# Weight slots of 1024 columns in place of 2048, in a two-block transformer kernel on one core

## The chip, the cores and the metric

The kernel runs on one core of one Trainium2 chip. The metric is the device time of one execution in microseconds, as the median of the runs shown; the profile is one further execution.

## The reference

Two transformer blocks are applied to x, 512 rows (positions) of 1024, all in float32. Cut to its products with weights:

```python
h = rms_norm(x, norm_mix_pre);  proj = h @ w_in                    # GLA q k v r a, NSA q k v gates, merge gates
o_gla = gla_mixer(...)                                             # 4 heads, chunks of 64
o_nsa = nsa_mixer(...)                                             # compressed, selected and window attention
mixed = sigmoid(merge_gla) * (o_gla @ w_proj_gla) + sigmoid(merge_nsa) * (o_nsa @ w_proj_nsa)
x = x + rms_norm(mixed @ w_out)
h = rms_norm(x);  x = x + rms_norm((silu(h @ w_ffn_gate) * (h @ w_ffn_up)) @ w_ffn_down)      # width 2816
# second block: gated convolutions and stick-breaking attention, then
x = x + concat(y_a, y_b, y_c) @ w_out_2
h2 = rms_norm(x);  x = x + square(relu(h2 @ w_ff1)) @ w_ff2                                   # width 4096
return rms_norm(x)
```

## The kernel before

Every product with a weight is made of three matmuls of rounded parts: a float32 matrix is split into a high part (rounded to the fp32r format) and the rest, and high x high, high x low and low x high are added up in PSUM. Activations are split once per stage (h_hi and h_lo, f_hi and f_lo). Weights come as one stream from HBM, and each piece is split on the chip just before its use. This path is what the change is about:

- SyncE's queue (SP) issues the loads of the stream into `w_raw`, three buffers of 1024 columns (512 KB each). Load p+3 is issued when both parts of piece p are made (`split` in `sync_program`, L2171).
- ScalarE makes `w_hi` (L1190 to L1196): it waits for the raw piece to land and for the tile that frees the slot, then copies.
- VectorE makes `w_lo` (L1598), raw minus high. Of every five pieces the one whose number is divisible by five is GpSimd's (L2077) instead.
- TensorE runs the linear tiles (L904), 24 matmuls of 512 columns for 8 row blocks. A tile is either "column" (128 output columns, all 8 row blocks of weights, output transposed) or "row" (128 rows of x by 512 output columns; the weights of a half of the output are used by four tiles in turn). Two PSUM banks take turns for these tiles, and ScalarE or VectorE empties each.

The weights lie in chunks. `plan` (L80) cuts the stream into chunks of at most 2048 columns times row blocks and fixes their order. `w_hi` and `w_lo` have four slots (`NW`); chunk n goes to slot n mod 4, so it can be split only when chunk n - 4 is done. A full chunk is split as two parts of 1024. A column chunk of 256 columns serves two tiles. A chunk of the first FFN's up products holds only 128 columns (it fills half of its slot); a row chunk holds four row blocks, so that a down stage with 6 or 5 row blocks takes two slots for each half.

`Score` (L246) writes one list of steps at build time, and each engine runs through that list in order: a step that an engine has no part in is passed over, and an instruction that waits holds up all behind it on its engine. `chunks_done` notes the tile after which a chunk is done, and `bring` then appends every split that the slots allow, right behind that tile. At the end of w_out, of the first FFN and of w_out 2 (`turn_behind`, L313) only `BETWEEN` = 3 splits may go before the last norm and transposes; the others follow them. The stages in order: norm; GLA with its tiles interleaved; compression; attention (NSA), with eight merge gate tiles ("mix gate") at fixed steps; merge; w_out; FFN 1 (groups of 6, 6, 5 and 5 row blocks); second mixer; w_out 2; FFN 2 (groups of 6, 6, 5, 5, 5 and 5; up of a group, then down of the group before, in two halves of four tiles each). A mix gate tile is emptied on ScalarE by three steps (L1249, L1251, L1253) before ScalarE goes on to the splits behind it. In the attention VectorE takes the row maximum of a score bank at L1904, ScalarE the exponential at L1440. "hid" (L1826) is the hidden layer of the compression. In the down tiles of FFN 2 VectorE adds the bank to x (L1715), which empties it. At a stage's start TensorE waits for the newest signal of ScalarE and VectorE, whatever instruction gave it (`hold.end`, L611; for example `nsa_start`, L1022, and `merge_start`, L1088).

## Time and profile before

| | us |
|---|---|
| median of 3 runs | 1782.38 (1781.13 to 1783.23) |
| profiled execution | 1781.47 |
| its span | 1779.7 |
| TensorE busy | 1628.9 |
| VectorE busy | 742.7 |
| ScalarE busy | 637.9 |
| GpSimd busy | 142.8 |
| mean granted TensorE clock | 0.953 of full |

The span is the time from the first to the last instruction that the profile records. Busy time leaves out register, branch and semaphore instructions. PE is TensorE's matmuls, PEld its weight loads, DVE VectorE, ACT ScalarE, POOL GpSimd and SP the queue from which the loads are issued. Matmuls overlap, and their ends are modelled: a matmul of 512 columns is shown with a mean of about 0.4 us where the next one starts sooner. "Idle before" is the time in which an engine stood still ahead of an instruction, with the instruction that released it.

### The profile page before, as it was taken

What the parts mean: (1) busy time and instruction counts of PE and PEld (TensorE: products, weight loads), DVE (VectorE), ACT (ScalarE), POOL (GpSimd) and SP (SyncE); (2) the same over time, 40 slices, a digit from 0 to 9 for tenths busy, and PEclk for the clock granted to TensorE, in tenths of its full rate; (3) what the DMA queues carried; (4) which work ended last, traced back from release to release, by engine and by line L of the source; (5) the groups of instructions that cost most, each with busy time, mean ns of one, the idle gap of its engine ahead of it and who ended that gap; (6) DMA issues with size and microseconds to landing.
All of it is one profiled execution on the core that took longest, in us unless ns stands there. A gap on an engine that the chain in (4) does not pass through costs nothing.

```text
span 1779.7 us, 17584 instructions
## 1 busy us (share of the span) xinstructions
PE 1628.9 (92%) x6994; PEld 1246.7 (70%) x6994; DVE 742.7 (42%) x1250; ACT 637.9 (36%) x1168; POOL 142.8 (8%) x75
## 2 busy tenths in 40 slices
PE   4999978878898999799999999698999799999998
PEld 2787767655446877588888887576667687877886
DVE  3244531344443344422423235457854543343343
ACT  6223421244453334422222224524463532222222
POOL 1001111000001111011010010100000000000100
PEclk9999997889999999899999999798999899999999
DMA  4122241100001232222222221321100322223222
GB/s 163 62 71 95 71 137 56 48 24 24 12 1 56 87 110 80 92 90 91 96 94 95 95 78 65 119 95 48 48 24 24 107 83 83 83 89 107 89 67 76
DMA packets 38658, 135.01 MB, mean 76 GB/s; under 512 B 5152, under 2 KB 5536, under 8 KB 38320
## 3 DMA queue, kind: packets, MB, share of 16 engines
q1 hardware_dynamic: 38576, 133.88, 22.2%
q8 instruction: 56, 0.92, 0.2%
q14 instruction: 26, 0.21, 0.0%
HBM read 131.76 MB, written 2.10 MB: 75 GB/s over the span
## 4 chain that ended last, share of the span: by engine, by line
PE 83%; DVE 7%; ACT 6%; DMA 2%; issue 1%; POOL 0%; SPq 0%; DVEq 0%; ACTq 0%
PE bank L904 70%; PE bank L1084 2%; DVE w_lo L1598 2%; PE bank L1069 2%; ACT w_hi L1195 2%; PE bank L1128 1%; DMA w_raw<-in_wstream 1%; DVE h_lo L1625 1%; PE bank L1078 1%; PE bank L1116 1%; PE bank L1142 1%; ACT junk L1203 1%; PE bank L1005 1%; ACT h_hi L1237 1%; PE bank L977 1%
## 5 line engine op out<-in xcount | busy, mean ns | idle before, releaser
L904 PE MATMUL bank<-h_hi,w_hi 128*128 128x512 f32 (+1 forms) x1080 | 443.3, 410 | 11.4 <-issue 6.5
L904 PE MATMUL bank<-h_hi,w_lo 128*128 128x512 f32 (+1 forms) x1080 | 437.5, 405 | 0.0
L904 PE MATMUL bank<-h_lo,w_hi 128*128 128x512 f32 (+1 forms) x1080 | 436.6, 404 | 0.0
L1598 DVE TENSOR_TENSOR w_lo<-w_raw,w_hi 128x1024 fp32r<-128x1024 f32 (+2 forms) x191 | 251.7, 1342 | 320.5 <-ACT w_hi L1195 320.5
L1195 ACT ACTIVATE w_hi<-w_raw 128x1024 fp32r<-128x1024 f32 (+3 forms) x239 | 234.1, 1020 | 308.5 <-PE bank L904 259.1
L904 PEld LDWEIGHTS bank<-h_hi,w_hi 128*128 128x128 f32 (+1 forms) x1080 | 209.4, 194 | 70.0 <-issue 13.3
L904 PEld LDWEIGHTS bank<-h_lo,w_hi 128*128 128x128 f32 (+1 forms) x1080 | 208.3, 193 | 52.7 <-issue 0.8
L904 PEld LDWEIGHTS bank<-h_hi,w_lo 128*128 128x128 f32 (+1 forms) x1080 | 209.0, 194 | 50.4 <-issue 0.8
L2077 POOL TENSOR_TENSOR w_lo<-w_raw,w_hi 128x1024 fp32r<-128x1024 f32 (+2 forms) x48 | 116.7, 2432 | 1428.3 <-ACT w_hi L1195 1428.3
L904 PE MATMUL bank<-w_hi,f_hi 128*128 128x512 f32 x432 | 172.3, 399 | 4.8 <-DVE x L1715 4.8
L904 PE MATMUL bank<-w_lo,f_hi 128*128 128x512 f32 x432 | 171.8, 398 | 0.0
L904 PE MATMUL bank<-w_hi,f_lo 128*128 128x512 f32 x432 | 170.5, 395 | 0.0
L904 PE MATMUL bank<-w_hi,h_hi 128*128 128x512 f32 (+1 forms) x256 | 98.9, 386 | 5.1 <-ACT h_hi L1483 5.1
L904 PEld LDWEIGHTS bank<-w_hi,f_hi 128*128 128x128 f32 x432 | 81.7, 189 | 25.1 <-DVE x L1715 6.1
L904 PE MATMUL bank<-w_lo,h_hi 128*128 128x512 f32 (+1 forms) x256 | 99.2, 388 | 0.0
L904 PE MATMUL bank<-w_hi,h_lo 128*128 128x512 f32 (+1 forms) x256 | 98.3, 384 | 0.0
L904 PEld LDWEIGHTS bank<-w_hi,f_lo 128*128 128x128 f32 x432 | 81.7, 189 | 20.1
L904 PEld LDWEIGHTS bank<-w_lo,f_hi 128*128 128x128 f32 x432 | 81.5, 189 | 20.0
L1715 DVE TENSOR_TENSOR x<-x,bank 128x512 f32<-128x512 f32 x48 | 32.7, 686 | 95.9 <-PE bank L904 95.7
L1069 PE MATMUL bank<-nsa_k,nsa_q 64*128 64x128 f32 (+3 forms) x128 | 50.8, 499 | 20.2 <-DVE nsa_stats L1904 20.0
L904 PEld LDWEIGHTS bank<-w_hi,h_hi 128*128 128x128 f32 x256 | 48.6, 190 | 17.7 <-issue 7.7
L904 PEld LDWEIGHTS bank<-w_hi,h_lo 128*128 128x128 f32 x256 | 48.5, 190 | 10.6
(263 smaller groups left out, 1644.2 us busy)
## 6 DMA issues: line engine op xcount, KB each, us to landing
w_raw<-in_wstream SPq DMA_DIRECT2D x224, 512.0 KB, 4.0
w_raw<-in_wstream SPq DMA_DIRECT2D x12, 256.0 KB, 2.7
x<-in_x SPq DMA_DIRECT2D x4, 512.0 KB, 7.3
w_k<-in_w_k SPq DMA_DIRECT2D x1, 2048.0 KB, 9.9
w_v<-in_w_v SPq DMA_DIRECT2D x1, 2048.0 KB, 8.7
x<-in_x SPq DMA_DIRECT2D x1, 2048.0 KB, 7.6
out<-acc SPq DMA_DIRECT2D x8, 256.0 KB, 2.0
con<-in_constants SPq DMA_DIRECT2D x1, 777.0 KB, 4.4
```

The lines of the kernel that those rows point to most:

```text
L904: m = e.matmul(o, still, moving, start=(k == 0 and j == 0), stop=(k == t.nk - 1 and j == 2))
L977: m = e.matmul(bank[:, CHUNK * n:CHUNK * (n + 1)], states[:, n - 1, P * j:P * j + P], qkd[:, 0, CHUNK * n:CHUNK * (n + 1)], start=False, s ...
L1005: m = e.matmul(bank[:, 0:NCMP], w1_of[x][:, l, :], windows[:, l, :], start=(l == 0), stop=(l == CL - 1))
L1069: e.matmul(bank[:, 0:width], nsa_q[rows, j, P * i:P * i + P], nsa_k[rows, br, 0:width], start=True, stop=True).then_inc(*nsa_tensor.now((" ...
L1078: m = e.transpose(bank[:, P * j:P * j + P], pr[:, j, P * kb:P * kb + P], ident)
L1084: e.matmul(banks[bank_of["nsa o", i, g]][0:DH, :], nsa_v[:, kb, vs], probs_t[:, turned_keys(i, br, g, kb) % 3, :], start=False, stop=(br = ...
L1116: m = e.matmul(bank[:, col:col + WIDTHS[j]], k2[r:r + DH, f % 3, P * j:P * j + P], q2[r:r + DH, f % 3, P * j:S], start=(c == 0), stop=Fals ...
L1128: e.matmul(bank[:, c:c0 + WIDTHS[j]], (upper_r if i == j else ones_r)[:, :], src[:, h % 2, START_OF[i]:START_OF[i] + WIDTHS[i]], start=Fal ...
L1195: e.activation(w_hi[:, n % NW, a:b], w_raw[:, p % NRAW, 0:b - a], ACT.Copy).then_inc(*hi_split.now(("w hi", p)))
L1598: e.tensor_tensor(w_lo[:, n % NW, a:b], w_raw[:, p % NRAW, 0:b - a], hi.bitcast(F32), ALU.subtract).then_inc(*lo_split.now(("w lo", p)))
L1715: e.tensor_tensor(into, into, bank[:, :], ALU.add).then_inc(*done)
L2077: e.tensor_tensor(w_lo[:, n % NW, a:b], w_raw[:, p % NRAW, 0:b - a], hi.bitcast(F32), ALU.subtract).then_inc(*lo_split_gpsimd.now(("w lo", ...
```

## The change

Chunks have at most 1024 columns times row blocks, and a chunk is one part: one load, one w_hi, one w_lo. There are eight slots. `bring` gives the next chunk the slot that has been free longest, and the list remembers the slot of each chunk and the tile that freed it. The order of the stream is no longer that of `plan`, but that in which tiles ask for chunks (`next_chunk` takes the first chunk left of its layer), and the stream in HBM is laid out in that order. A column chunk serves one tile (two with 4 row blocks, in "proj nsa"); a row chunk of 512 columns holds two row blocks, one of 280 columns ("nsa rows") three. GpSimd waits in addition for its own last GLA instruction before it clears v4 (at the compression's start). SBUF space for w_hi and w_lo stays the same. The diff, cut to its core:

```diff
@@ -54,8 +54,7 @@
 _w2 = dict(ab=256, ac=256, ah=256, glu=512, q=512, k=512, v=512)
 OFF2 = dict(zip(_w2, np.cumsum([0] + list(_w2.values()))[:-1].tolist()))
-CH = 2048
-HALF = CH // 2
+CH = 1024
 def cols(start, n):
...
@@ -89,8 +88,9 @@
     def by_row(layer, w, c, row0, nk):
-        for a in range(0, nk, 4):
-            out.append((layer, w, row0 + a * P, min(4, nk - a), c))
+        rows = CH // len(c)
+        for a in range(0, nk, rows):
+            out.append((layer, w, row0 + a * P, min(rows, nk - a), c))
     o = OFF1
     by_column("gla a", "w_in", cols(o["ga"], 16))
...
@@ -224,17 +224,9 @@
     width: int
-CHUNKS = plan()
-PARTS = []
-for _n, (_, _, _, _nk, _c) in enumerate(CHUNKS):
-    _size = _nk * len(_c)
-    for _a in range(0, _size, HALF):
-        PARTS.append((_n, _a, min(_size, _a + HALF), P * sum(nk * len(c) for _, _, _, nk, c in CHUNKS[:_n])))
-FIRST_PART = {}
-for _p, _part in enumerate(PARTS):
-    FIRST_PART.setdefault(_part[0], _p)
-NW, NRAW = 4, 3
+NW, NRAW = 8, 3
+ALL = 10 ** 6
 WIDTHS = [S - P * j for j in range(TT)]
 UNITS = [[(2, 0), (3, WIDTHS[2])], [(1, 0)], [(0, 0)]]
...
@@ -248,26 +240,29 @@
     def __init__(self):
         self.steps, self.tiles = [], []
-        self.used = self.split = 0
-        self.chunk_done = {}
+        self.left = {}
+        for chunk in catalogue():
+            self.left.setdefault(chunk[0], []).append(chunk)
+        self.total = sum(len(chunks) for chunks in self.left.values())
+        self.chunks, self.split = [], 0
+        self.slot_of, self.freed_by = {}, {}
+        self.slots = [(slot, None) for slot in range(NW)]
         self.write()
     def add(self, *step):
         self.steps.append(step)
-    def bring(self, most=len(PARTS)):
-        end = min(len(PARTS), self.split + most)
-        while self.split < end:
-            n = PARTS[self.split][0]
-            if n >= NW and n - NW not in self.chunk_done:
-                return
+    def bring(self, most=ALL):
+        end = min(self.total, self.split + most)
+        while self.split < end and self.slots:
+            self.slot_of[self.split], self.freed_by[self.split] = self.slots.pop(0)
             self.add("split", self.split)
             self.split += 1
     def next_chunk(self, layer):
-        n, self.used = self.used, self.used + 1
-        assert CHUNKS[n][0] == layer, (CHUNKS[n][0], layer)
-        return n
+        self.chunks.append(self.left[layer].pop(0))
+        return len(self.chunks) - 1
     def tile(self, *args):
         t = Tile(len(self.tiles), *args)
...
@@ -275,16 +270,15 @@
         self.add("tile", t)
         return t
-    def chunks_done(self, chunks, t, most=len(PARTS)):
-        for n in chunks:
-            self.chunk_done[n] = t.n
+    def chunks_done(self, chunks, t, most=ALL):
+        self.slots += [(self.slot_of[n], t.n) for n in chunks]
         self.bring(most)
     def columns(self, layer, use, n_tiles, f0=0, nk=KD, width=P):
         f = 0
         while f < n_tiles:
             n = self.next_chunk(layer)
-            here = len(CHUNKS[n][4]) // width
+            here = len(self.chunks[n][4]) // width
             for at in range(here):
                 t = self.tile(layer, (*use, f0 + f), "column", [n], at, nk, width)
                 if at == here - 1:
...
@@ -299,11 +293,15 @@
             order.sort(key=lambda step: step[1])
         for n, i in order:
             if n not in held:
-                held[n] = [self.next_chunk(layer) for _ in range((nk + 3) // 4)]
-            t = self.tile(layer, (*use, n, i), "row", held[n], i, nk, len(CHUNKS[held[n][0]][4]))
+                k = 0
+                held[n] = []
+                while k < nk:
+                    held[n].append(self.next_chunk(layer))
+                    k += self.chunks[held[n][-1]][3]
+            t = self.tile(layer, (*use, n, i), "row", held[n], i, nk, len(self.chunks[held[n][0]][4]))
             yield t
             if i == TT - 1:
-                self.chunks_done(held[n], t, 0 if tile_by_tile and n != halves[-1] else len(PARTS))
+                self.chunks_done(held[n], t, 0 if tile_by_tile and n != halves[-1] else ALL)
     def finish(self, *gens):
         for g in gens:
...
@@ -590,7 +588,18 @@
         self.add("ffn start", 2)
         self.ffn(2, FFN2_GROUPS, 1, lambda i: self.add("store", i))
         self.add("end")
-        assert self.used == len(CHUNKS)
+        assert len(self.chunks) == self.total
+SCORE = Score()
+CHUNKS = SCORE.chunks
+SIZES = [nk * len(c) for _, _, _, nk, c in CHUNKS]
+STARTS = [P * sum(SIZES[:n]) for n in range(len(CHUNKS))]
+def plan():
+    return CHUNKS
...
@@ -809,10 +817,8 @@
         def weights(n):
             nk, c = CHUNKS[n][3], CHUNKS[n][4]
-            return [w[:, n % NW, 0:nk * len(c)].rearrange("p (k c) -> p k c", k=nk) for w in (w_hi, w_lo)]
-        def part_of(n, k):
-            return FIRST_PART[n] + k * len(CHUNKS[n][4]) // HALF
+            slot = score.slot_of[n]
+            return [w[:, slot, 0:nk * len(c)].rearrange("p (k c) -> p k c", k=nk) for w in (w_hi, w_lo)]
         def ffn_of(layer):
             return (FFN1_GROUPS, FFN2_GROUPS)[layer - 1]
...
@@ -886,10 +892,10 @@
                 bank = next_bank("linear", ("tile", t.n))
                 for k in range(t.nk):
                     a_hi, a_lo = operands(t, k)
-                    chunk = t.chunks[0] if t.by == "column" else t.chunks[k // 4]
-                    w_k = k if t.by == "column" else k % 4
-                    hold.wait_ge(*at("w hi", part_of(chunk, w_k)))
-                    hold.wait_ge(*at("w lo", part_of(chunk, w_k)))
+                    rows = CHUNKS[t.chunks[0]][3]
+                    chunk, w_k = t.chunks[k // rows], k % rows
+                    hold.wait_ge(*at("w hi", chunk))
+                    hold.wait_ge(*at("w lo", chunk))
                     hi, lo = weights(chunk)
                     if t.by == "column":
                         ws = slice(t.at * t.width, (t.at + 1) * t.width)
...
@@ -1187,13 +1193,13 @@
                 e.activation(block_r[:, :], C("block"), ACT.Copy).then_inc(*norm_scalar.now(("consts r",)))
                 hold.wait_ge(*at("vec"))
-            def split(p):
-                n, a, b, _ = PARTS[p]
-                hold.wait_ge(*at("raw", p))
-                if n >= NW:
-                    hold.wait_ge(*at("tile", score.chunk_done[n - NW]))
-                e.activation(w_hi[:, n % NW, a:b], w_raw[:, p % NRAW, 0:b - a],
-                             ACT.Copy).then_inc(*hi_split.now(("w hi", p)))
+            def split(n):
+                size = SIZES[n]
+                hold.wait_ge(*at("raw", n))
+                if score.freed_by[n] is not None:
+                    hold.wait_ge(*at("tile", score.freed_by[n]))
+                e.activation(w_hi[:, score.slot_of[n], 0:size], w_raw[:, n % NRAW, 0:size],
+                             ACT.Copy).then_inc(*hi_split.now(("w hi", n)))
             junk_done = [(None, 0)]
...
@@ -2068,14 +2073,13 @@
             def start():
                 hold.wait_ge(*at("con"))
-            def split(p):
-                n, a, b, _ = PARTS[p]
-                if p % 5:
+            def split(n):
+                slot, size = score.slot_of[n], SIZES[n]
+                if n % 5:
                     return
-                hi = w_hi[:, n % NW, a:b]
-                hold.wait_ge(*at("w hi", p))
-                e.tensor_tensor(w_lo[:, n % NW, a:b], w_raw[:, p % NRAW, 0:b - a], hi.bitcast(F32),
-                                ALU.subtract).then_inc(*lo_split_gpsimd.now(("w lo", p)))
+                hold.wait_ge(*at("w hi", n))
+                e.tensor_tensor(w_lo[:, slot, 0:size], w_raw[:, n % NRAW, 0:size], w_hi[:, slot, 0:size].bitcast(F32),
+                                ALU.subtract).then_inc(*lo_split_gpsimd.now(("w lo", n)))
             def gla_start():
                 hold.wait_ge(*at("end", "in", "tensor"))
...
@@ -2103,6 +2107,7 @@
                 hold.wait_ge(*at("end", "gla", "tensor"))
                 hold.wait_ge(*at("end", "gla", "scalar"))
                 hold.wait_ge(*at("end", "gla", "vector"))
+                hold.wait_ge(*at("end", "gla", "gpsimd"))
                 e.memset(v4[:, :, :], 0.0).then_inc(*set_gpsimd.now(("v4 zero",)))
             def nsa_start():
...
@@ -2152,27 +2157,25 @@
-            def load_part(p):
-                if p < len(PARTS):
-                    n, a, b, offset = PARTS[p]
-                    size = CHUNKS[n][3] * len(CHUNKS[n][4])
-                    src = wstream[offset:offset + P * size].rearrange("(p n) -> p n", p=P)
-                    e.dma_start(w_raw[:, p % NRAW, 0:b - a], src[:, a:b]).then_inc(
-                        *raw_landed[p % NRAW].now(("raw", p)))
+            def load_chunk(n):
+                size = SIZES[n]
+                e.dma_start(w_raw[:, n % NRAW, 0:size],
+                            wstream[STARTS[n]:STARTS[n] + P * size].rearrange("(p n) -> p n", p=P)).then_inc(
+                    *raw_landed[n % NRAW].now(("raw", n)))
             def start():
                 e.dma_start(con[:, :], consts).then_inc(*con_landed.now(("con",)))
                 e.dma_start(vec[:, :], vectors).then_inc(*vec_landed.now(("vec",)))
                 for i in range(TT):
                     e.dma_start(x0[:, i, :], x_rows[:, i, :]).then_inc(*x_landed[i].now(("x", i)))
-                for p in range(NRAW):
-                    load_part(p)
-            def split(p):
-                if p + NRAW < len(PARTS):
-                    hold.wait_ge(*at("w hi", p))
-                    hold.wait_ge(*at("w lo", p))
-                    load_part(p + NRAW)
+                for n in range(NRAW):
+                    load_chunk(n)
+            def split(n):
+                if n + NRAW < len(CHUNKS):
+                    hold.wait_ge(*at("w hi", n))
+                    hold.wait_ge(*at("w lo", n))
+                    load_chunk(n + NRAW)
             def ends(stage):
                 hold.wait_ge(*at("end", stage, "tensor"))
```

## Rows read from the trace of the kernel before

**Rows 1.** The page, part 1: busy us, share of the span, instructions.
```profile
PE 1628.9 (92%) x6994; PEld 1246.7 (70%) x6994; DVE 742.7 (42%) x1250; ACT 637.9 (36%) x1168; POOL 142.8 (8%) x75
```

**Rows 2.** Timeline of TensorE, second FFN: start us, us, instruction [idle before <- releaser].
```profile
1501.09 0.50 PE L904 MATMUL bank<-w_hi,f_hi 128*128 128x512 f32 x1 [1.00 <-DVE x L1715]
...
1564.41 0.51 PE L904 MATMUL bank<-w_hi,f_hi 128*128 128x512 f32 x1 [1.34 <-DVE x L1715]
...
1624.63 0.80 PE L904 MATMUL bank<-w_hi,f_hi 128*128 128x512 f32 x1 [2.46 <-DVE x L1715]
```

**Rows 3.** Chain that ended last, second FFN: start us, us, what, count.
```profile
1491.79 1.07 ACT w_hi L1195
...
1494.18 3.92 DMA w_raw<-in_wstream
...
1499.21 1.23 DVE w_lo L1598
...
1624.63 148.85 PE bank L904 x630
```

**Rows 4.** Timeline of TensorE, GLA stage.
```profile
155.93 0.50 PE L904 MATMUL bank<-h_hi,w_hi 128*128 128x512 f32 x1 [1.59 <-ACT kc_vc L1299]
```

**Rows 5.** Timeline of TensorE, GpSimd and VectorE at three stage starts.
```profile
335.27 0.39 PE L1036 MATMUL bank<-kc_t,nsa_q 64*128 64x31 f32 x1 [4.16 <-DVE w_lo L1598]
...
546.04 2.34 POOL L2077 TENSOR_TENSOR w_lo<-w_raw,w_hi 128x1024 fp32r<-128x1024 f32 x1 [174.84 <-ACT w_hi L1195]
...
546.95 2.52 DVE L1598 TENSOR_TENSOR w_lo<-w_raw,w_hi 128x1024 fp32r<-128x1024 f32 x1 [7.63 <-ACT w_hi L1195]
...
549.57 0.77 PE L904 MATMUL bank<-h_hi,w_hi 128*128 128x512 f32 x1 [6.50 <-issue]
...
668.12 0.77 PE L904 MATMUL bank<-w_hi,h_hi 128*128 128x512 f32 x1 [5.06 <-ACT h_hi L1483]
```

**Rows 6.** Timeline of TensorE, attention, behind the gate tiles.
```profile
372.55 0.58 PE L1069 MATMUL bank<-nsa_k,nsa_q 64*128 64x128 f32 x1 [4.84 <-DVE nsa_stats L1904]
...
416.70 0.79 PE L1069 MATMUL bank<-nsa_k,nsa_q 64*128 64x256 f32 x1 [3.61 <-DVE nsa_stats L1904]
...
471.93 0.59 PE L1069 MATMUL bank<-nsa_k,nsa_q 64*128 64x384 f32 x1 [2.19 <-DVE nsa_stats L1904]
```

**Rows 7.** Windows: us, busy (x) of PE, PEld, DVE, ACT, POOL, then PEclk, DMA, GB/s.
```profile
155.90:161.50 5.60, 5.57 (x17) 4.45 (x18) 5.53 (x5) 3.84 (x7) 3.30 (x1) 0.70 0.53 187
...
549.50:555.10 5.60, 5.53 (x18) 4.48 (x19) 4.35 (x3) 4.28 (x8) 4.80 (x4) 0.74 0.56 182
...
668.10:673.70 5.60, 5.58 (x17) 4.47 (x18) 5.44 (x4) 1.22 (x3) 4.89 (x3) 0.66 0.32 106
...
1213.50:1219.10 5.60, 5.60 (x16) 4.42 (x16) 5.39 (x11) 1.54 (x3) 0.00 (x0) 0.59 0.00 0
...
1624.60:1630.20 5.60, 5.57 (x18) 4.49 (x19) 0.97 (x2) 0.00 (x0) 0.00 (x0) 0.73 0.28 94
```

**Rows 8.** Timeline of GpSimd, the fourth such half of the second FFN.
```profile
1682.83 2.41 POOL L2077 TENSOR_TENSOR w_lo<-w_raw,w_hi 128x1024 fp32r<-128x1024 f32 x1 [20.61 <-ACT w_hi L1195]
```

**Rows 9.** Timeline of VectorE, compression, the same step for k and for v.
```profile
292.28 2.31 DVE L1826 TENSOR_SCALAR hid<-hid 128x31 f32<-128x31 f32 x1
...
320.63 0.17 DVE L1826 TENSOR_SCALAR hid<-hid 128x31 f32<-128x31 f32 x1
```

**Rows 10.** Chain that ended last, end of w_out and end of the second mixer.
```profile
723.30 2.36 DVE w_lo L1598 x2
...
1334.27 1.78 issue
```

**Rows 11.** Timeline of VectorE and TensorE, second mixer.
```profile
1188.26 0.74 DVE L1980 SCALAR_TENSOR_TENSOR cat<-gb,con,cat 128x512 f32<-128x512 f32 x1
...
1203.61 2.84 DVE L1980 SCALAR_TENSOR_TENSOR cat<-gb,con,cat 128x512 f32<-128x512 f32 x1
...
1210.07 0.58 PE L1128 MATMUL bank<-sp_hi,upper_r 128*128 128x256 f32 x1 [6.85 <-DVE sp_lo L2031]
```

20 lines of the change are left out of this document (9 added, 11 removed).

## The prediction

> **What bounds the kernel now.** I read the page first: TensorE is busy 1628.9 of 1779.7 us, 92% [rows 1], and the chain that ended last closes with 630 matmuls of the linear tiles in a row, 0.236 us each [rows 3]. The linear work can't shrink by this change: the same matmuls run before and after. So I looked for where TensorE stands still, going through its own instructions in order of time and keeping each whose "idle before" is over 0.4 us. All idle together is 1779.7 - 1628.9 = 150.8 us, and the question is which of it ends with a weight split (a w_hi copy on ScalarE, L1195, and a w_lo subtraction on VectorE, L1598, or on GpSimd, L2077). Four kinds do.
>
> (a) In the second FFN three idles sit in the middle of a "down" stage, where nothing but weights is being fetched [rows 2]. The chain of waits through the first of them shows why [rows 3]: when the first half of the down tiles is done, two slots of 2048 come free and four parts are split at once. Three raw parts are there; the fourth has to be reloaded (3.92 us) before its w_hi and w_lo, and VectorE's queue is in order, so the addition that empties the next tile's bank (L1715) stands behind that w_lo. (b) After the four "nsa rows" tiles everything that they had blocked is split in one burst of eight, with the same reloads in it; TensorE waits 1.59 us and then runs below full clock [rows 4]. (c) At stage starts TensorE waits for the newest signal of the other engines, and that is a pair of splits put there just before: 4.16 us at the start of the attention, 6.50 us at the merge, 5.06 us at w_out [rows 5]. (d) Inside the attention, a pair of splits after each second gate tile holds VectorE back from the score maximum (L1904) [rows 6].
>
> **The change part by part.** With one tile's columns per slot, each column tile frees one slot and brings one split, where two tiles freed one and brought two. A half of a down stage with 6 or 5 row blocks holds 3 slots of 8, where it held 2 of 4. As all eight slots are always full and each freed one is refilled at once, the place and the number of every split follow by counting: numbers 0 to 7 at the start, then one per column tile, four at the end of a half with 8 row blocks, three with 5 or 6, three after the narrow "nsa rows" tiles. That gives 238 splits for 239, the same matmuls and bytes; a raw part stays 512 KB, so DMA and split durations stay. A number divisible by five is GpSimd's. All loads stay in SP's queue, in the order of the splits.
>
> 1. FFN 2. At the end of a half exactly three splits are due, and three raw parts are there, so no reload stands before L1715. Three w_hi at 1.07 and the last w_lo at 1.23 end 4.4 to 5 us after the half; L1715 ends 0.7 later, before the 7.0 us (two tiles of 15 matmuls at 0.236) at which TensorE wants the bank. Gone: 1.00 + 1.34 + 2.46 [rows 2], and after the third the granted clock, 0.73 for 5.6 us, a mixture of 1.2 and 2.4 GHz: 5.6 x 0.27 = 1.5 us [rows 7]. Sum 6.3. A check in the same trace: at the fourth such place the fourth part went to GpSimd [rows 8]; VectorE was not held, and TensorE shows no idle. Bounds: 4 to 8 less.
> 2. GLA. The rows hold three slots of eight, the other five go round, so the burst is gone: 1.59 [rows 4] and 5.6 x 0.30 = 1.7 of clock [rows 7]: 3.3. Bounds 0 to 5.
> 3. Compression. VectorE's first step on "hid" takes 2.31 us where GpSimd subtracts beside it, 0.17 in its second round [rows 9]. After the change the only split there is number 39, VectorE's: 2.1 less of the wait for hid. Bounds 0 to 3.
> 4. Stage starts. Attention start: one split (43) for two, one w_lo less, 1.2 [rows 5]. Merge start: one (51, VectorE's) for two; now the pair is w_hi twice, and a w_lo of 2.52 beside GpSimd's 2.34 [rows 5]; one pair less: 549.5 becomes 545.0 + 1.1 + 1.2 = 547.3, 2.2 less. w_out: one w_hi less ahead of h_hi, 1.0. Sum 4.4. Bounds 1 to 7.
> 5. Attention, on the other side. Of the eight gate tiles four are followed by splits now: the idles after them are 4.84 (a pair, one GpSimd's), 3.61 (a pair on VectorE), 2.19 (a single, VectorE's), and the merge's. Afterwards each is followed by one: 44, 45 (GpSimd), 46, 47, 48, 49, 50 (GpSimd), 51. The single one's row, 2.19, is the price of a new VectorE split behind ScalarE's three sigmoid steps, and there are three (44, 46, 48): +6.6. The GpSimd one (50) holds only ScalarE, 1.07: +1.0. The 4.84 [rows 6] loses VectorE's w_lo, of the kind that took 2.52 beside GpSimd, and half of a ScalarE pair, 1.07, not all of it on the path: -3.0; the 3.61 becomes a 2.19: -1.4. The single one stays. Sum +3.2. The trace shows no split at the other four tiles, so I bound it: nothing per new split at one end, at the other the whole way, 1.9 for the sigmoids, 1.07 and 1.23, 4.2 each, thus -4 to +10; 2.19 is taken since it is the same operation after the same kind of tile.
> 6. Ends of stages. Before the last transposes at most three splits may go. At the end of w_out the slots allow two now (2.36 of w_lo in the chain) and will allow three, all VectorE's (72 to 74): +1.2 [rows 10]. After FFN 1 three and three, no change. After w_out 2 three and three, but the first (170) is GpSimd's. Beside GpSimd's 2.34 a w_lo took 2.52 for 1.23 [rows 3, 5]: 1.2 more for the second, none for the first, and the last ends about 1.2 later: +1.2. Sum +2.4, bounds 0 to 4.
>  The Trainium skill, "SBUF — State Buffer", section "SBUF: two separate sides", says that VectorE operations with two SBUF inputs and GpSimd operations take a shared port as an exclusive lock. By that rule this place, where the share of VectorE looks lighter, is slower, not faster. The 2.52 us agrees: it ends 1.1 us after GpSimd's operation does. Without the rule one would put -1.1 there.
> 7. Second mixer. After the fourth qk tile a pair (one GpSimd's) becomes one VectorE split (159): the convolution step beside GpSimd takes 2.84 for 0.74, 2.1 of the 6.85 wait that follows [rows 11]. The last pair before w_out 2 loses GpSimd's part, under which VectorE's two L2022 steps hold a wait of 1.78 us [rows 10]: -1.5. Pairs at the other fill tiles cause no idle over 0.4, so single ones elsewhere are put at 1.1 together. Sum -2.5, bounds -5 to +4.
>  FFN 1 already has one part per tile, and the first stage splits the same three before its last turn: 0. The added GpSimd wait at the compression's start costs nothing: GpSimd's own earlier work ends long before TensorE's.
>
> Sum: -6.3 - 3.3 - 2.1 - 4.4 + 3.2 + 2.4 - 2.5 = -13.0. The profiled execution took 1781.47 (its span is 1779.7, 1.8 around it), 0.9 under the median 1782.38. 1781.47 - 13.0 = 1768.5; on the median 1769.4.
>
> **The rivals.**
> R1, slower: the single splits cost more than the pairs. In latency-bound stretches the fixed part of the delay is that VectorE stands behind w_hi, which stands behind the tile's own ScalarE steps; halving the pair does not halve that. With 4.2 us and 1.5 of clock at the three new VectorE places (17.1), nothing won at the 4.84 and 3.61, and 2.19 at five new places in the second mixer (11.0): +28.1 for the +0.7 of items 5 and 7. -13.7 + 28.1 = +14.4: 1796.8. It decides from 13.7 / 8 = 1.7 us per new place on. For: 2.19 is over that. Against: the second mixer's pairs show no idle. Chance 0.1.
> R2, the stalls don't go: the third raw part is late too, because a GpSimd subtraction (2.4) holds its reload, and items 1 and 2 stay. -13.0 + 9.6 = -3.4: 1779.0, hardly to be told from no change. For: NRAW stays three. Against: in the chain only the fourth part waits for a landing (3.92) [rows 3]; between two halves lie four tiles, 14 us. Chance 0.14.
> R3, faster: shorter idles keep the clock up. The granted clock is 0.74, 0.66 and 0.59 in the 5.6 us behind the waits that end at 549, 668 and 1210 [rows 7]; items 4 and 7 shorten just these. Full clock there gives 5.6 x (0.26 + 0.34 + 0.41) = 5.7 more, and item 5 at nothing 3.2 more: 1760.5. Against: the waits only shorten, to 4.3, 4.1 and 4.8, and the clock fell after 2.46 as well [rows 2, 7]. Chance 0.14.
>  The Trainium skill, "TensorE: Matmul & The Clock Gate", section "What's actually happening", says that throttled is the default state and activity releases it. The rows agree; by it the sign of R3 is right only where the idle really goes away, as in items 1 and 2.
>
> **How the numbers follow.** Forecast 0.6, R1 0.1, R2 0.14, R3 0.14, anything else 0.02. The forecast's own range is 1763 to 1778. The range reaches past R3 by item 6's lower bound, to 1758, and, past R2, to the nearer half of the way to R1, 1783. About 0.2% (3.6 us) is what a measurement of this kernel can tell from no change: faster than 1778.8 are the forecast, R3 and a third of R2 and of R1's milder forms, 0.78; within it most of R2, 0.13; slower 0.09.
>
> **What would show it.** Right: no idle before L904 from VectorE's x L1715 in FFN 2, no wait of w_hi for a reload inside the down halves; the burst behind the nsa rows gone; 547 for 549.5 in the merge's start relative to its last gate tile; new idles of about 2 us before L1069 after the first, third and fifth gate tile. Wrong: idles of 4 us there, a late raw part in FFN 2, or new low-clock stretches in attention.

## Result, and the profile after

The changed kernel takes 1791.05 us (median of 4, 1789.63 to 1793.69), beside 1782.81 for the kernel before in the same set: a ratio of 1.0050, with an interval of 1.0032 to 1.0067. It is slower by 8.2 us, where the prediction has it faster by 13. The profiled execution took 1790.11 (span 1788.3, 8.6 more than before).

Parts 1 and 2 of the page of the changed kernel:

```profile
span 1788.3 us, 17591 instructions
...
PE 1644.1 (92%) x6994; PEld 1255.9 (70%) x6994; DVE 730.5 (41%) x1249; ACT 639.4 (36%) x1167; POOL 138.7 (8%) x75
...
PEclk9999997878899999899999999798999899999999
```

TensorE executes the same 6994 instructions as in [rows 1], and is busy 15.2 us longer (1644.1 for 1628.9). It stands still for 144.2 us, 6.6 less than before. So the idle time did shrink, and the loss is in how long the same matmuls take. The mean granted clock is 0.946 for 0.953.

The windows by stage, both kernels, cut at the same matmuls (GLA, compression, attention, merge, w_out, FFN 1 to w_out 2, FFN 2). Columns: length, PE busy (instructions), PEld, DVE, ACT, POOL, PEclk, DMA share, GB/s. Before:

```profile
48.72:267.40 218.68, 204.51 (x1007) 163.41 (x1007) 85.46 (x112) 70.48 (x111) 24.74 (x13) 0.97 0.25 85
267.40:343.34 75.94, 62.40 (x300) 52.29 (x300) 19.25 (x38) 13.71 (x23) 6.12 (x4) 0.77 0.17 60
343.34:549.57 206.23, 178.20 (x675) 100.73 (x673) 86.04 (x313) 95.19 (x224) 4.69 (x2) 0.91 0.04 13
549.57:668.12 118.55, 113.49 (x480) 91.27 (x481) 50.06 (x46) 42.89 (x59) 18.70 (x10) 0.98 0.29 97
668.12:732.01 63.89, 51.33 (x225) 41.45 (x225) 28.75 (x60) 32.61 (x96) 4.88 (x3) 0.87 0.19 67
732.01:1405.49 673.48, 634.40 (x2696) 493.12 (x2697) 302.23 (x456) 244.04 (x429) 48.63 (x22) 0.96 0.23 77
1405.49:1779.66 374.17, 363.16 (x1536) 290.80 (x1536) 151.80 (x183) 108.92 (x157) 30.55 (x13) 0.99 0.26 89
```

After:

```profile
49.99:272.39 222.40, 207.47 (x1007) 165.34 (x1007) 84.53 (x111) 70.96 (x110) 22.72 (x13) 0.96 0.24 81
272.39:345.56 73.17, 62.92 (x300) 52.91 (x300) 18.17 (x38) 13.72 (x23) 5.18 (x4) 0.78 0.17 62
345.56:563.99 218.43, 189.43 (x675) 106.49 (x673) 86.29 (x314) 96.35 (x225) 4.71 (x2) 0.86 0.05 17
563.99:682.42 118.43, 114.50 (x480) 92.02 (x481) 43.65 (x45) 42.15 (x58) 18.18 (x10) 0.98 0.26 90
682.42:748.56 66.14, 52.44 (x225) 42.23 (x225) 29.89 (x61) 33.78 (x97) 4.86 (x3) 0.86 0.20 71
748.56:1420.19 671.63, 633.77 (x2696) 492.70 (x2697) 299.78 (x455) 243.69 (x428) 47.35 (x22) 0.97 0.23 76
1420.19:1788.30 368.11, 361.91 (x1536) 290.63 (x1536) 149.05 (x183) 108.62 (x157) 31.14 (x13) 0.99 0.26 90
```

With the 1.3 us by which the GLA's first tile starts later (49.99 for 48.72), by stage:

| stretch | predicted | measured |
|---|---|---|
| before the GLA's first v tile | 0 | +1.3 |
| GLA | -3.3 | +3.7 |
| compression, with the attention's start | -3.3 | -2.8 |
| attention, with the merge's start | +1.0 | +12.2 |
| merge, with w_out's start | -1.0 | -0.1 |
| w_out and its end | +1.2 | +2.3 |
| FFN 1, second mixer, w_out 2 | -1.3 | -1.9 |
| FFN 2 | -6.3 | -6.1 |
| sum | -13.0 | +8.6 |

The attention row carries the result. Its length less its busy time is 28.0 us of idle before and 29.0 after, only 1.0 more, but TensorE is busy 11.2 us longer for the same 675 instructions, at a granted clock of 0.86 for 0.91.

TensorE's timeline of the changed kernel, the waits that the prediction priced or should have:

```profile
48.94 0.69 PE L944 MATMUL bank<-a_low,w_alpha 16*128 16x512 f32 x1 [2.75 <-DMA w_alpha<-in_gla_w_alpha]
...
231.91 0.80 PE L969 MATMUL bank<-v_gla,kd_rows 64*128 64x256 f32 x2 [3.10 <-ACT kd_rows L1392]
...
251.81 0.32 PE L983 MATMUL bank<-qkd,states 128*128 128x64 f32 x1 [1.55 <-DVE states L1795]
...
298.82 0.42 PE L1021 MATMUL bank<-hid,w 128*128 128x31 f32 x1 [4.15 <-DVE hid L1835]
...
337.49 0.39 PE L1042 MATMUL bank<-kc_t,nsa_q 64*128 64x31 f32 x1 [3.03 <-DVE w_lo L1603]
...
360.22 0.48 PE L1075 MATMUL bank<-nsa_k,nsa_q 64*128 64x128 f32 x2 [1.56 <-DVE nsa_stats L1909]
...
380.93 0.58 PE L1075 MATMUL bank<-nsa_k,nsa_q 64*128 64x128 f32 x1 [4.26 <-DVE nsa_stats L1909]
...
401.96 0.79 PE L1075 MATMUL bank<-nsa_k,nsa_q 64*128 64x256 f32 x1 [3.93 <-DVE nsa_stats L1909]
...
425.01 0.48 PE L1075 MATMUL bank<-nsa_k,nsa_q 64*128 64x256 f32 x1 [2.48 <-DVE nsa_stats L1909]
...
453.23 1.00 PE L1075 MATMUL bank<-nsa_k,nsa_q 64*128 64x384 f32 x1 [3.21 <-DVE nsa_stats L1909]
...
563.99 0.77 PE L910 MATMUL bank<-h_hi,w_hi 128*128 128x512 f32 x1 [4.31 <-DVE w_lo L1603]
...
745.80 0.45 PE L935 MATMUL bank<-con,acc_mix 128*128 128x128 f32 x1 [12.89 <-ACT acc_mix L1230]
...
1224.70 0.58 PE L1134 MATMUL bank<-sp_hi,upper_r 128*128 128x256 f32 x1 [4.76 <-DVE sp_lo L2036]
```

The waits at the starts of stages are as priced: 3.03 for 4.16 and 4.31 for 6.50 of [rows 5]. So is the second mixer, 4.76 for 6.85 of [rows 11]. In the attention 4.84 became 4.26 and 3.61 became 2.48 [rows 6], and 3.93 and 3.21 stand where no split stood before. The 1.56 behind the first gate tile follows another wait of 1.70 us.

Behind the shorter waits at the merge's and w_out's start the granted clock is lower than in [rows 7], 0.53 for 0.74 and 0.50 for 0.66 in the same 5.6 us:

```profile
563.92:569.52 5.60, 5.54 (x14) 4.39 (x15) 4.40 (x3) 4.22 (x8) 4.85 (x4) 0.53 0.29 94
682.40:688.00 5.60, 5.58 (x13) 4.44 (x14) 5.43 (x4) 1.41 (x3) 4.88 (x3) 0.50 0.20 79
```

That is 5.6 x 0.21 = 1.2 us and 5.6 x 0.16 = 0.9 us, an estimate from these rows, of the 2.2 and 1.1 us that the waits gave.

### The profile page after: what moved, and what is told of

Its sections match the earlier page's. It is cut to its first block, busy times and chain, and to the rows that moved or that the text cites. A ratio compares the mean times of both kernels' runs of the same rounds, so it can differ in the third digit from the quotient of the medians.

```text
span 1788.3 us, 17591 instructions
## 1 busy us (share of the span) xinstructions
PE 1644.1 (92%) x6994; PEld 1255.9 (70%) x6994; DVE 730.5 (41%) x1249; ACT 639.4 (36%) x1167; POOL 138.7 (8%) x75
## 4 chain that ended last, share of the span: by engine, by line
PE 87%; DVE 6%; ACT 5%; DMA 1%; issue 1%; SPq 0%; DVEq 0%; ACTq 0%
PE bank L910 73%; PE bank L1090 2%; PE bank L1075 2%; DVE w_lo L1603 2%; PE bank L1134 1%; PE bank L1122 1%; ACT w_hi L1201 1%; DVE h_lo L1630 1%; PE bank L1148 1%; PE bank L1084 1%; PE bank L1011 1%; ACT junk L1209 1%; PE bank L983 1%; PE bank L1063 1%; ACT h_hi L1243 1%
## 5 line engine op out<-in xcount | busy, mean ns | idle before, releaser
L1603 DVE TENSOR_TENSOR w_lo<-w_raw,w_hi 128x1024 fp32r<-128x1024 f32 (+2 forms) x190 | 245.4, 1304 | 331.2 <-ACT w_hi L1201 331.0
L1201 ACT ACTIVATE w_hi<-w_raw 128x1024 fp32r<-128x1024 f32 (+3 forms) x238 | 238.0, 1024 | 319.8 <-PE bank L910 296.5
L2081 POOL TENSOR_TENSOR w_lo<-w_raw,w_hi 128x1024 fp32r<-128x1024 f32 (+2 forms) x48 | 112.8, 2350 | 1409.6 <-ACT w_hi L1201 1409.6
L1075 PEld LDWEIGHTS bank<-nsa_k,nsa_q 64*128 64x128 f32 x128 | 22.6, 213 | 49.8 <-DVE nsa_stats L1909 31.6
```

The source lines that it names most:

```text
L1075: e.matmul(bank[:, 0:width], nsa_q[rows, j, P * i:P * i + P], nsa_k[rows, br, 0:width], start=True, stop=True).then_inc(*nsa_tensor.now((" ...
L1201: e.activation(w_hi[:, score.slot_of[n], 0:size], w_raw[:, n % NRAW, 0:size], ACT.Copy).then_inc(*hi_split.now(("w hi", n)))
L1603: e.tensor_tensor(w_lo[:, slot, 0:size], w_raw[:, n % NRAW, 0:size], w_hi[:, slot, 0:size].bitcast(F32), ALU.subtract).then_inc(*lo_split. ...
L2081: e.tensor_tensor(w_lo[:, slot, 0:size], w_raw[:, n % NRAW, 0:size], w_hi[:, slot, 0:size].bitcast(F32), ALU.subtract).then_inc(*lo_split_ ...
```

## The experiments

Beside the times I give the attention's length, from its first gate tile to the merge's start. Each time is a median with its ratio to the kernel before in the same set, whose own median was 1781.63 to 1782.81 us; each length comes from the one profiled execution.

**Undo parts of it.** Pairs behind even gate tiles only, in the attention (and, in the second kernel, behind every second column tile everywhere), cut to its core:

```diff
-                    self.chunks_done([n], t)
+                    self.chunks_done([n], t, 0 if pairs and f % 2 == 0 else ALL)
```

> The changed kernel, but the splits behind the eight gate tiles of the attention go in pairs again, behind tiles 2, 4, 6 and 8; slots and stream stay. Theory A (the loss is the place of the splits: a split at a gate tile that had none makes a new wait, and behind it the clock is low): the attention, first gate tile to merge start, takes 206 us for 218.4, its granted clock goes from 0.86 to 0.91, the whole 12 us less, 1779. Theory B (the loss of granted clock in the attention has nothing to do with where the splits lie, but comes from the stages before it being slower or from the run): 218 us stay, 1791. Theory C (only the waits themselves): TensorE's idle there was 28.0 before and is 29.0 now, so 1 us at most, 1790.

Measured: 1784.58 us, 1.0012 [0.9996, 1.0028]; attention 212.9.

> The changed kernel, with splits in pairs behind every second column tile in all stages; eight slots and 1024 columns stay, so what is left of the change is the freeing of each slot by itself at the row stages. Theory A: the losses in attention (12 us) and in late GLA (4.5 us between 222 and 253) go, the gains in the second FFN (6) stay, the gains of one split less at stage starts (about 4) go: 1778 to 1781. Theory B (smaller slots are themselves the loss, by more waits and signals): near 1791.

Measured: 1788.73 us, 1.0032 [1.0021, 1.0043]; attention 214.4 (in an execution of 1783.61, among the fastest of the twelve). Both stayed short of the first theory's 1779 and 1778 to 1781. Pairs in the attention give back about half of its loss. Pairs in all stages gave less in the whole time, 1788.73 for 1784.58.

The next kernel makes seven splits ahead of the GLA's start and the eighth behind it:

```diff
-        self.bring()
-
+        self.bring(4)
         self.add("gla start")
+        self.bring()
```

> The changed kernel, but seven splits before the GLA start and the eighth behind it, as before. Theory A (the load of w_alpha is issued when ScalarE's newest signal of the first stage is there, and with eight splits that is one reload later): TensorE's wait for w_alpha falls from 2.75 to 0.9 us and the low clock behind it (1.6 us) goes: 1791.0 - 3.4 = 1787.6. Rival: the 2.75 is scatter of the load's landing: no change.

Measured: 1787.06 us, 1.0027 [1.0017, 1.0037]; attention 218.6. The wait for w_alpha is 0.45 us in its trace, for 2.75, and the GLA's v tiles start at 48.15, for 49.99 in the changed kernel. SyncE, which issues that load, waits for ScalarE's newest signal, and that is the eighth split.

**FFN 2 alone, with four slots.**

```diff
-                self.chunks_done(held[n], t, 0 if tile_by_tile and n != halves[-1] else len(PARTS))
+                self.chunks_done(held[n], t, 0 if tile_by_tile and n != halves[-1] else
+                                 3 if layer == "down 2" and n == 0 else len(PARTS))
```

> The kernel before, with at most three splits after the first half of each down stage of the second FFN, the fourth after the second half. Theory: the three waits behind L1715 (1.00, 1.34, 2.46) and the low clock after the third go with no change of slots: second FFN 368 for 374.2 us, 1782.4 - 6.2 = 1776.4. Rival (it takes the eight slots, which hold two spare chunks): the next up stage then lacks weights and waits, 1782 or more.

Measured: 1775.54 us, 0.9961 [0.9946, 0.9976]. The second FFN takes 367.2 us, for 374.2 before and 368.1 in the changed kernel. No wait for VectorE's addition to x (L1715 in the kernel before) is left in its second FFN. Item 1 is confirmed, and it doesn't need the eight slots.

**Who holds whom in the attention.**

```diff
-                if n % 5 == 0:
+                if n % 5 == 0 or n in (44, 46, 48):
```

(and GpSimd's own test the other way round)

> The changed kernel with the splits 44, 46 and 48, behind the first, third and fifth gate tile, given to GpSimd, so that VectorE has no w_lo at these three places; ScalarE's w_hi stays. If VectorE standing behind w_lo is what the new places cost, the attention (first gate tile to the merge's start, 206.2 us before, 218.4 after the change) falls to about 212 and the time to about 1785. If it is ScalarE's part, or the granted clock falls at the same points whatever VectorE does, the attention stays within 2 us of 218 and the time at 1790; VectorE's two-input steps beside GpSimd's 2.35 us would then add up to 1 us at each place.

Measured: 1787.34 us, 1.0011 [0.9995, 1.0027], between the two expectations; attention 221.4. That length is of an execution of 1790.23, the slowest of the ten. VectorE's own w_lo isn't needed for these waits: behind the first, second and third gate tile they are 3.37, 4.26 and 3.28 us. Behind the fifth, 3.21 became 2.11. GpSimd's w_lo took the place of VectorE's here, so this run doesn't tell what ScalarE's w_hi does alone.

Next, no split behind the first seven gate tiles, eight behind the last. With the same edit to the columns, this and the later kernels state how many splits go behind each of the eight gate tiles; here 0 0 0 0 0 0 0 8:

> The changed kernel with no split behind the first seven gate tiles and all eight behind the last one. If the splits' places are the cause, the attention up to its last gate tile loses the idles that end with them: before the change 4.84 + 3.61 + 2.19 us stand there, so it should end under the 206 us of the kernel before by some 5 to 10 us, and the merge's start is then late by the six more w_hi and their reloads (4 to 8 us): in all 1780 to 1788. If the granted clock is low in the attention whatever the splits do, the attention up to the last gate tile stays at 210 or more, and the time goes to 1793 to 1797 with the late merge.

Measured: 1783.50 us, 0.9989 [0.9972, 1.0006]. Up to its last gate tile the attention takes 184.6 us, for 193.8 before and 208.2 in the changed kernel. The heap of eight then costs a wait of 19.11 us at the merge's start, and the whole attention is 209.6. Its windows between the first six gate tiles, columns as above:

```profile
349.61:366.69 17.08, 15.18 (x68) 11.13 (x67) 5.80 (x37) 6.43 (x22) 0.00 (x0) 0.85 0.00 0
366.69:383.54 16.85, 14.53 (x65) 10.04 (x64) 5.20 (x29) 6.61 (x21) 0.00 (x0) 0.86 0.00 1
383.54:405.82 22.28, 19.86 (x76) 12.68 (x74) 11.01 (x45) 10.49 (x27) 0.00 (x0) 0.88 0.00 1
405.82:430.11 24.29, 21.75 (x91) 12.35 (x90) 10.47 (x45) 10.50 (x28) 0.00 (x0) 0.93 0.00 0
430.11:457.92 27.81, 27.61 (x105) 14.28 (x104) 14.18 (x54) 15.96 (x38) 0.00 (x0) 1.00 0.00 1
```

The same five in the changed kernel:

```profile
345.56:366.75 21.19, 17.92 (x68) 12.52 (x67) 7.23 (x39) 7.79 (x24) 0.00 (x0) 0.74 0.07 25
366.75:388.84 22.09, 17.82 (x65) 12.33 (x63) 6.34 (x28) 7.34 (x20) 2.34 (x1) 0.65 0.07 24
388.84:414.57 25.73, 21.71 (x76) 13.77 (x75) 12.24 (x46) 11.44 (x28) 0.00 (x0) 0.81 0.06 21
414.57:442.51 27.94, 23.12 (x92) 12.54 (x91) 11.69 (x46) 11.55 (x29) 0.00 (x0) 0.88 0.05 19
442.51:476.57 34.06, 30.82 (x105) 16.32 (x104) 15.41 (x55) 17.08 (x39) 0.00 (x0) 0.89 0.05 16
```

The sums are 108.3 and 131.0 us. Of the 22.7 between them 10.2 is idle and 12.5 is longer busy time: five splits at five places, 4.5 us each, over half of it clock. Before, the same stretch took 118.0 (461.35 less 343.34): 9.7 us for four splits at two places. So by these three profiles the price goes with the place more than with the split: 4.5 us for a single, 4.9 for a pair.

How one split does it, in the timelines of ScalarE and VectorE behind the second gate tile of the changed kernel:

```profile
376.47 1.04 ACT L1201 ACTIVATE w_hi<-w_raw 128x1024 fp32r<-128x1024 f32 x1
377.42 0.39 ACT L1446 ACTIVATE probs<-probs,nsa_stats 128x128 f32<-128x128 f32 x1
...
378.52 1.43 DVE L1925 TENSOR_TENSOR nsa_stats<-nsa_stats,nsa_g 128x4 f32<-128x4 f32 x1
```

The same steps in the kernel 0 0 0 0 0 0 0 8, where no split stands there:

```profile
374.41 0.39 ACT L1446 ACTIVATE probs<-probs,nsa_stats 128x128 f32<-128x128 f32 x1
...
375.51 0.17 DVE L1925 TENSOR_TENSOR nsa_stats<-nsa_stats,nsa_g 128x4 f32<-128x4 f32 x1
...
376.65 0.37 PE L1075 MATMUL bank<-nsa_k,nsa_q 64*128 64x128 f32 x1 [2.05 <-DVE nsa_stats L1909]
```

w_hi stands ahead of the softmax's exponentials (L1446), about 1.0 us. Then a product of 128x4 takes 1.43 us for 0.17, because GpSimd's w_lo (2.34 us, from 377.59) runs beside it; it ends when that ends. Together 2.2 us, and TensorE's wait is 4.26 for 2.05. The Trainium skill, "SBUF — State Buffer", section "SBUF: two separate sides", says that a VectorE operation with two SBUF inputs and a GpSimd operation that reads SBUF take a shared port as an exclusive lock, and the one that starts second waits for the whole of the other; this trace agrees (379.95 us and 379.93).

Then the placement of the kernel before (0 2 0 2 0 1 0 2), with eight slots:

> The changed kernel with the splits in the attention where the kernel before has them: none behind odd gate tiles, two behind the second and fourth, one behind the sixth, two behind the eighth. If the placement and the number of the splits make the loss, the attention returns from 218.4 us to 206 to 208 and the time to 1779 to 1781. If the attention's loss hangs on something else that the eight slots bring, or on where the granted clock happens to fall, it stays at 212 or more, as with pairs behind each second tile (212.9 and 214.4), and the time at 1784 or more.

Measured: 1781.52 us, 0.9992 [0.9975, 1.0009]; attention 208.5. That is half a us above what the first theory gave, and well under the second's. It also corrects the price of a pair: from the first to the sixth gate tile this kernel takes 121.8 us, 13.4 more than with no split there, 6.7 for each pair. The other eight-slot kernels with pairs at these two places take 121.7 to 123.7.

And the counterpart: the kernel before, four slots, with the second split of two pairs moved behind the next gate tile (0 1 1 1 1 1 0 2):

```diff
+                spread = use == ("mix gate",) and f < KD - 1
...
-                    self.chunks_done([n], t)
+                    self.chunks_done([n], t, 1 if spread else len(PARTS))
+                elif spread:
+                    self.bring(1)
```

> The kernel before with four slots, and only this changed: of the two pairs of splits behind the second and fourth gate tile the second one goes behind the third and fifth gate tile. If the new places are the cause, the attention grows from 206.2 us by 4 to 8 us, since two of the changed kernel's three new VectorE places are made, and the time goes to 1786 to 1790. If the loss needs the eight slots, nothing is lost and the halved pairs give back up to 2 us: 1780 to 1782.

Measured: 1796.22 us, 1.0067 [1.0048, 1.0085]; attention 221.3 (idle 29.6, busy 191.7). Nothing but two places is new, and the whole loss of the changed kernel is there, if not more: over twice the 4 to 8 us that were expected. (The lengths are of an execution of 1799.29, near the slowest of the ten, 1799.45.) The waits are the changed kernel's, to the hundredth:

```profile
375.95 0.58 PE L1072 MATMUL bank<-nsa_k,nsa_q 64*128 64x128 f32 x1 [4.26 <-DVE nsa_stats L1907]
...
396.62 0.79 PE L1072 MATMUL bank<-nsa_k,nsa_q 64*128 64x256 f32 x1 [3.93 <-DVE nsa_stats L1907]
...
453.23 0.59 PE L1072 MATMUL bank<-nsa_k,nsa_q 64*128 64x384 f32 x1 [3.21 <-DVE nsa_stats L1907]
```

**Do the losses add up, and is there a better placement?** The next kernel takes seven splits at the start, pairs up to the attention, 0 2 0 2 0 1 0 2 in the attention, and two splits instead of three at w_out's end. I call it the combined kernel.

> The changed kernel with four things put back or mended together: seven splits before the GLA's start (4.0 us less in its own run), splits in pairs behind every second column tile up to the attention's start (the run with all pairs reached the first gate tile 5.9 us earlier than the changed kernel), the attention's splits as in the kernel before (9.5 us less in its own run), and two splits instead of three before w_out's last turn (1.2 by my price). If these losses lie in separate places they add up, the start's and the GLA's only in part, as both are read at the first gate tile: 1791.1 - 4.0 - 4.5 - 9.5 - 1.2 = 1772, within 4 us. If the granted clock takes back elsewhere what is won, 1778 or more.

Measured: 1772.28 us, 0.9941 [0.9925, 0.9957]; attention 210.5. The losses add up as expected. The next kernel has of these four edits only the pairs up to the attention.

> The changed kernel with splits in pairs behind every second column tile up to the attention's start and nothing else. If the splits' places in the GLA's last part (the stretch in which the changed kernel lost 4.5 us against the one before) are the cause there, the first gate tile comes at about 340 us for 345.6, and the time is 1785 to 1787. If that was the clock's chance, the first gate tile stays at 344 or later and the time at 1789 or more.

Measured: 1791.14 us, 1.0047 [1.0031, 1.0063]; attention 222.8. Each expectation is half met: the first gate tile comes at 340.98, as expected, and the time is that of the changed kernel. The attention, the same instructions with the same splits, took 4.4 us more. Its window between the fourth and fifth gate tile, for 27.94 us at 0.88 in the fence above:

```profile
408.50:441.09 32.59, 27.95 (x92) 14.53 (x91) 11.77 (x46) 11.73 (x29) 0.00 (x0) 0.72 0.05 16
```

The waits over 0.5 us in it are the same (2.48, 0.54 and 1.62, for 2.48, 0.61 and 1.63). Only the clock differs. Each of the two lengths came twice: 27.94 also with seven splits at the start, 32.58 also in the four-slot kernel with the moved splits.

The combined kernel with the placement 0 0 0 2 0 2 0 2:

> As the combined kernel, with the splits in the attention only behind its fourth, sixth and eighth gate tile, two each. The idles behind the second gate tile (2.59 and 3.38 us, for 2.05 where no split stood) go, and TensorE keeps its clock there; one more split stands behind the sixth. If each place costs by itself, the attention gets 2 to 5 us shorter than the combined kernel's 208 and the time is 1768 to 1771. If the reloads or the clock take it back, it's 1772 or more.

Measured: 1770.64 us, 0.9937 [0.9921, 0.9954]; attention 204.3.

The same with 0 0 0 0 0 3 0 3:

> As the combined kernel, with the splits in the attention only behind its sixth and eighth gate tile, three each. Up to the sixth gate tile the attention should go as where no split stood (108 us from the first gate tile, for 118 before), the three behind the sixth cost 2 to 5 us, and the merge's start waits for one more w_hi and w_lo than with two, about 2 us: the attention is 200 to 205 us and the time 1766 to 1770. If a heap of three costs more than two places of one or two, it's 1772 or more.

Measured: 1766.00 us, 0.9908 [0.9891, 0.9925]; attention 202.7. It beats both kernels, by 15.7 and 25.1 us of the medians. At w_out's end its wait is 11.76, for 12.89 with three splits.

**What of this is the attention, the slots, the pairs?** The changed kernel with 0 0 0 0 0 3 0 3 and nothing else:

```diff
-        gate_tiles = self.columns("merge gates", ("mix gate",), KD)
+        gate_tiles = self.columns("merge gates", ("mix gate",), KD, most=(0, 0, 0, 0, 0, 3, 0, 3))
```

> The changed kernel with the attention's splits only behind its sixth and eighth gate tile, three each, and nothing else. If the attention's new places are most of the loss and cost the same whatever stands before them, the attention goes from 218.4 us to the combined kernel's 202.7, and the time to 1791.1 - 15.7 = 1775. If a stretch at low clock ahead of it decides how it goes, the time is 1779 or more.

Measured: 1769.50 us, 0.9938 [0.9923, 0.9953]; attention 200.7. That is 21.6 us less, and 17.8 of them are in the attention, more than the theory of the places had (15.7 in all). Where eight splits stood behind the gate tiles, six do now, and two come behind the merge's start; these two cost nothing that the whole time shows. TensorE's timeline:

```profile
371.08 0.37 PE L1075 MATMUL bank<-nsa_k,nsa_q 64*128 64x128 f32 x1 [2.06 <-DVE nsa_stats L1909]
...
389.10 0.48 PE L1075 MATMUL bank<-nsa_k,nsa_q 64*128 64x256 f32 x1 [2.33 <-DVE nsa_stats L1909]
...
466.24 1.01 PE L1075 MATMUL bank<-nsa_k,nsa_q 64*128 64x384 f32 x1 [5.47 <-DVE nsa_stats L1909]
...
544.58 0.77 PE L910 MATMUL bank<-h_hi,w_hi 128*128 128x512 f32 x1 [6.58 <-DVE w_lo L1603]
```

Two long waits, 5.47 and 6.58, stand behind splits; the 2.06 and 2.33 stand there without any split too. It makes 24.3 us of idle in the attention for 29.0, and 176.4 busy for 189.4. From the sixth to the seventh gate tile, with three splits between them, it takes 41.3 us, for 37.8 with none: 3.5 us for the place. Here, though, the amount counts. All kernels from the sixth to the seventh gate tile:

| splits behind the sixth | length, us | of it idle |
|---|---|---|
| none | 37.8 | 2.9 |
| one | 37.4 to 38.8 | 4.7 to 5.3 |
| two | 39.8 to 40.3 | 5.9 to 6.2 |
| three | 41.3 to 41.5 | 8.0 to 8.1 |

One split there costs next to nothing in length, where the first five places cost 3.4 to 6.3 us each in the changed kernel.

> The kernel before with four slots of 2048, and two edits: at most three splits at the half of a down stage in FFN 2 (6.3 us less in its own run), and in the attention three splits behind the sixth gate tile and three behind the eighth, none behind the others. If placement is all that counts and not the slots' size, it comes to 1775.5 less the 4 to 8 us that the attention gave in the combined kernels with the same places: 1768 to 1772, as good as the combined kernel less its own 3 us at the other places. If the eight slots themselves give more than FFN 2 (fewer splits at the starts of stages, the burst gone), it stays at 1772 or more, over 6 us behind the combined kernel's 1766.

Measured: 1770.49 us, 0.9941 [0.9925, 0.9956]; attention 201.7. With four slots the two edits reach what the eight slots reach with the same placement (1769.5).

The combined kernel with single splits in the GLA and the compression:

> As the best combined kernel (1766), without the pairs in the GLA and the compression: single splits there as in the changed kernel. If the pairs there are worth what the traces show between 222 and 340 us (4 to 6 us), the time is 1770 to 1772; if they are worth nothing in the end, as the run with these pairs alone was no faster than the changed kernel, it stays at 1765 to 1767.

Measured: 1767.54 us, 0.9921 [0.9905, 0.9938]; attention 200.6. The intervals of this and of the kernel with the pairs (0.9891 to 0.9925) overlap: what the pairs in the GLA are worth stays open, within some 2 us. Its four executions (1766.19 to 1768.29) all lie under those of the four-slot kernel in the same set (1768.93 to 1774.02), but the intervals overlap: some 3 us for the eight slots are likely and not shown.

All kernels by their splits behind the eight gate tiles:

| splits | attention, us |
|---|---|
| 0 1 1 1 1 1 0 2 (four slots) | 221.3 |
| 1 1 1 1 1 1 1 1 | 218.4, 218.6, 222.8; with three on GpSimd 221.4 |
| 0 2 0 2 0 2 0 2 | 212.9, 214.4 |
| 0 2 0 2 0 1 0 2 | 206.2, 206.4 (four slots), 208.5, 210.5 |
| 0 0 0 0 0 0 0 8 | 209.6 |
| 0 0 0 2 0 2 0 2 | 204.3 |
| 0 0 0 0 0 3 0 3 | 200.7, 202.7, 200.6, 201.7 (four slots) |

One placement spreads over 2 to 4 us; the placements lie 20 us apart. The digits of a placement add up to the splits that stand in the attention, eight, seven or six; what is missing to eight follows behind the merge's start.

## Why the prediction was wrong

**Item 5 failed, by its missing clock term.** Its idle time was right in the sum. The merge's start gave back 2.2 us, and all idle in the attention rose by 1.0, so the gate tiles' share rose by 3.2, the very sum that item 5 names. But items 1 and 2 count the clock behind a wait, and item 5 doesn't. Behind the shorter but more numerous waits the same matmuls took 11.2 us more. The bound of +10 was of 4.2 us at each new place and had no clock in it either; measured is 12.2 + 2.2 = 14.4. That is 11.2 of the 21.6 us between forecast and result; the start and the GLA have 8.3.

That the idle sum came out is luck: its terms were off and made up for each other. Read as idle between two gate tiles, against the kernel before, the three new VectorE places cost 1.4, 1.6 and 3.0 us, 6.0 in all for 6.6. The place of the 4.84 gave 1.8 and not 3.0 (the wait itself only 0.6, since the w_hi ahead of the exponentials and GpSimd's w_lo beside the small VectorE step stayed). The place of the 3.61 gave 0.6 and not 1.4. The sixth gave 0.5, put at nothing, and the seventh, priced at 1.0, cost 0.1.

**The GLA (item 2) and the "0" for the start.** The burst went (the stretch behind the nsa rows is 3.6 us shorter, 3.3 were named). But at the start the eighth split delays w_alpha: 2.75 us for 0.91; without this the median was 3.99 us lower, the intervals overlapping by a little. The prediction looked only at the turn's splits and not at SyncE's wait behind the eighth. In the GLA's last part a w_hi ahead of kd_rows (L1392) and a w_lo ahead of the states (L1795) made two waits, 3.10 (for 2.15) and 1.55 (new), 4.5 us with their clock in the profile; whether the whole kernel pays for them, the runs with pairs leave open.

**Right:** item 1 (6.3; measured 6.1, of which 4.8 idle and 1.3 busy), item 3 (the wait for hid is 4.15 us, for 6.30 before: 2.15 less for 2.1), item 4 (1.1, 2.2, 1.1 for 1.2, 2.2, 1.0 in the waits; the merge with w_out's start kept only 0.1 of its 1.1, as the clock behind the merge's start was lower), item 7 (2.09 for 2.1 in its main term). Item 6 had w_out's end at +1.2; the wait is 12.89 for 11.75, 1.14 more, and 1.1 us of longer busy time doubled it to 2.3 (0.9 of them by the estimate for w_out's start above). At w_out 2's end, also +1.2, the wait is 9.8 for 8.7.

**The rivals.** R1 held for the attention: halving the pair doesn't halve the delay, and it alone put a clock term at the new places (1.5 each). Its condition, over 1.7 us per new place, was met more than twice over (4.5). Its idle of 4.2 us per place was too much, though (1.4 to 3.0); the clock made up for it. It lost its other half, as the second mixer gained. R2 didn't come: behind the down halves of FFN 2 no w_hi waits for a landing, where before the change four did (3.3 to 3.7 us each). R3 had the clock gain from shorter waits. At two of its three places it was lower instead, 0.53 for 0.74 and 0.50 for 0.66, and only in the second mixer higher, 0.71 for 0.59; in the attention, where the waits also became more numerous, it lost. The chance of 0.1 for R1 was too small: its idle price stood beside the measured 2.19, and the rows of the same trace [rows 7] show the clock behind waits of 1.6 to 6.9 us, 0.59 to 0.74.

## What to carry to other kernels

In a latency-bound stretch (one where each engine mostly waits for another's last step) ask at how many places foreign work enters the chain, and at which, before you ask how much of it there is. Behind the second and the fourth gate tile two splits cost little more than one (22.1 to 23.7 us for 21.4 to 22.2, and 28.4 to 31.6 for 26.7 to 32.6, with 16.8 to 18.3 and 24.3 to 24.4 for none). Behind the sixth one is nearly free and three cost 3.5. A heap of eight at one place cost a wait of 19.11 us. The move from many small waits to a few long ones won 17.8 us in the attention, with the same 675 TensorE instructions and two splits fewer in it. How much of this is the number of places and how much the choice of cheap ones, these runs don't separate.

Price each wait with the clock behind it, in every term of the sum and not only where it helps. A finer grain of buffers is a gain only together with the freedom to hold back what it makes possible early. Where that freedom was used, most of the gain came with four slots too (1770.5 us, for 1769.5, 1767.5 and 1766.0 with eight).

## What the hardware showed that I had not expected

- The clock was worth more than the idle time. The granted clock in the attention is 0.91, 0.86 and 0.92 in the kernels with 206.2, 218.4 and 200.7 us, a mixture of 1.2 and 2.4 GHz: 218.4 x 0.14 x 2 = 61 us at the lower level, for 206.2 x 0.09 x 2 = 37 before. Each such us does half its work, so these 24 us cost 12. It was low behind waits of 1.6 to 4.3 us between short bursts of small matmuls. The Trainium skill, "TensorE: Matmul & The Clock Gate", section "What's actually happening", has the lower level as the default and activity as what lifts it. The rows agree in the sign: in the kernel 0 0 0 0 0 0 0 8 the stretch with 0.2 us of idle has 1.00, the four with 1.9 to 2.5 us have 0.85 to 0.93. They don't agree in the size, as the next point shows.
- Equal instructions with equal waits aren't equally long: 27.94 us at 0.88 and 32.59 at 0.72 for the same 92 matmuls. Six kernels whose instructions are the same up to the first gate tile reached it at 343.92, 345.56, 345.60, 346.99, 348.25 and 349.61 us. A difference of 4 us between two single profiles is no finding in such a kernel, and the prices of single places above are read from such profiles.
- A VectorE step on 128x4 took 1.43 us beside GpSimd's subtraction, eight times its 0.17. It ended when GpSimd's operation did, so what it cost here was the rest of that operation.
